# A hybrid decoder trunk: bf16 weight copies written in the first block's pass instead of the second's

**Profiler page.** The page is one execution under the profiler, slowest core; times in us unless marked ns, Lnnn a source line. Parts: engine busy times, 40 slices in busy tenths (PEclk is TensorE's granted clock), DMA queues, the critical chain, the costliest instruction groups (busy, mean ns, idle before and its releaser), DMA issues.

```text
span 1999.3 us, 33359 instructions; the slowest of 8 cores (1982.1 to 1999.3 us)
## 1 busy us (share of the span) xinstructions
PE 1814.7 (91%) x10024; PEld 828.7 (41%) x10024; DVE 1359.8 (68%) x2093; ACT 1186.3 (59%) x1838; POOL 233.6 (12%) x494
## 2 busy tenths in 40 slices
PE   5786999987889999999998998999978999999999
PEld 2333444433334444444443444444433344443444
DVE  6898577876686755777768776487665555684552
ACT  4887657745758564655767757475366444575440
POOL 1222022212100212111100111100000000000000
PEclk9998999989899999999999999999988999999999
DMA  8785687978654889999985799966413244342454
GB/s 174 141 149 127 147 161 149 192 165 191 121 130 142 168 149 210 215 229 218 241 204 184 164 215 220 234 224 213 165 57 124 95 150 151 103 152 96 134 162 145
DMA packets 112078, 330.52 MB, mean 165 GB/s; under 512 B 14752, under 2 KB 33312, under 8 KB 111904
## 3 DMA queue, kind: packets, MB, share of 16 engines
q0 software_dynamic: 31392, 113.65, 35.0%
q1 hardware_dynamic: 80512, 214.74, 33.1%
HBM read 375.60 MB, written 66.39 MB: 221 GB/s over the span
## 4 chain that ended last, share of the span: by engine, by line
PE 65%; DMA 10%; DVE 8%; issue 7%; ACT 7%; POOL 1%; SPq 0%; DVEq 0%; ACTq 0%; POOLq 0%
PE ps_ps L708 37%; PE ps_ps L911 12%; PE ps_ps L867 5%; DMA sb_Er<-er_scr 3%; DMA sb_ring_fw<-w 3%; DVE sb_maccw L1541 2%; PE ps_ps L1044 2%; DMA sb_ring_mw<-w 2%; DMA w<-sb_ring_fw 2%; PE ps_ps L703 1%; PE ps_ps L1019 1%; PE ps_ps L822 1%; PE ps_ps L1001 1%; PE ps_ps L788 1%; ACT sb_faccw L1067 1%
## 5 line engine op out<-in xcount | busy, mean ns | idle before, releaser
L708 PE MATMUL ps_ps<-sb_hF,sb_ring_fw 128*128 128x512 bf16 x2464 | 551.7, 380 | 7.9 <-DVE sb_faccw L1663 4.0
L708 PE MATMUL ps_ps<-sb_hM,sb_ring_mw 128*128 128x512 bf16 x1536 | 367.3, 386 | 27.0 <-DVE sb_maccw L1541 20.6
L708 PEld LDWEIGHTS ps_ps<-sb_hF,sb_ring_fw 128*128 128x128 bf16 x2464 | 237.1, 98 | 293.4 <-issue 20.1
L1663 DVE SCALAR_TENSOR_TENSOR sb_faccw<-ps_ps,sb_cst,sb_faccw 128x512 f32<-128x512 f32 x352 | 260.7, 748 | 104.7 <-ACT sb_faccw L1310 87.5
L911 PE MATMUL ps_ps<-sb_ring_fw,sb_uF 128*128 128x512 bf16 x1408 | 324.7, 386 | 3.7 <-DMA sb_ring_fw<-w 3.7
L1541 DVE SCALAR_TENSOR_TENSOR sb_maccw<-ps_ps,sb_cst,sb_maccw 128x512 f32<-128x512 f32 x336 | 248.7, 747 | 44.3 <-ACT sb_maccw L1143 31.3
L1310 ACT ACTIVATE sb_faccw<-ps_ps,sb_cst 128x512 f32<-128x512 f32 x176 | 135.4, 776 | 206.0 <-PE ps_ps L708 192.4
L708 PEld LDWEIGHTS ps_ps<-sb_hM,sb_ring_mw 128*128 128x128 bf16 x1536 | 144.6, 99 | 211.1 <-issue 62.4
L911 PEld LDWEIGHTS ps_ps<-sb_ring_fw,sb_uF 128*128 128x128 bf16 x1408 | 136.3, 99 | 173.3 <-issue 24.5
L1677 DVE TENSOR_TENSOR sb_uF<-sb_uF,ps_ps 128x512 bf16<-128x512 bf16 x176 | 117.5, 681 | 47.3 <-PE ps_ps L708 33.1
L1876 POOL DMA_DIRECT2D sb_ring_fw<-w x152 | 82.8, 545 | 398.8 <-PE ps_ps L708 145.4
(11 more groups left out here) (262 smaller groups left out, 2435.2 us busy)
## 6 DMA issues: line engine op xcount, KB each, us to landing
sb_ring_fw<-w POOLq DMA_DIRECT2D x152, 512.0 KB, 9.7
sb_ring_fw<-w SPq DMA_DIRECT2D x142, 512.0 KB, 3.9
w<-sb_ring_fw SPq DMA_DIRECT2D x76, 512.0 KB, 10.4
sb_ring_mw<-w SPq DMA_DIRECT2D x74, 512.0 KB, 5.8
sb_ring_mw<-w POOLq DMA_DIRECT2D x64, 512.0 KB, 9.5
w<-sb_ring_mw SPq DMA_DIRECT2D x32, 512.0 KB, 8.4
sb_Er<-er_scr SPq DMA_DIRECT2D x28, 512.0 KB, 8.5
sb_xR<-x SPq DMA_DIRECT2D x16, 512.0 KB, 6.7
```

The lines of the kernel that those rows point to most:

```text
L708: last = e.matmul(ps[:, bk, :], w[:, kc, :], src[:, kc, :], start=(kc == 0), stop=(kc == 7))
L1663: e.scalar_tensor_tensor(v, ps[:, bk, :], C(f"fcw{l}_{k}", j), v, OP.mult, OP.add).then_inc(*gtap_v.by(b, l, j, k - 1))
```

**Timings so far.**

| what | value |
|---|---|
| time, median of 3 runs | 2013.2 us (2012.26 to 2015.3) |
| the profiled execution's own time | 2000.95 us |
| its span on the slowest core | 1999.3 us (cores: 1982.1 to 1999.3) |
| TensorE busy | 1814.7 us, 91% |
| VectorE busy | 1359.8 us, 68% |
| ScalarE busy | 1186.3 us, 59% |
| mean granted TensorE clock | 0.968 to 0.974 of full speed |
| the chain that ended last | TensorE 65%, DMA 10%, VectorE 8%, issue 7%, ScalarE 7% |
| HBM read and written | 375.60 MB and 66.39 MB, 221 GB/s |

**Reference program.**

```python
for layer in range(DEPTH):                       # DEPTH = 2
    if layer < N_A_LAYERS:
        h = rms_norm(x, a_norm[i])
        x = x + mamba2_mixer(h, a_in_proj[i], ..., a_out_proj[i])   # 1024 -> 6176, 2048 -> 1024
    else:
        kv = rms_norm(x, kv_norm) @ w_kv + b_kv
        ...
        h = rms_norm(x, b_norm[i])
        q = (h @ w_q[i] + b_q[i]).reshape(b, s, ATT_Q_HEADS, ATT_HEAD_DIM)
        ...
        att = sliding_window_sink_attention(q, k_shared, v_shared, sinks[i])
        x = x + att @ w_o[i] + b_o[i]
    x = x + conv_ffn(x, f_norm[layer], f_w_in[layer], ..., f_w_down[layer])  # 1024 -> 2 x 2816 -> 1024
```

**Change tried.** A tile of the mixer or of the first FFN is now written back in block 0 and loaded as bf16 from block 1 on. Tiles of attention and of the second FFN keep block 1. All five `ORDER` strings are replaced by new ones of the same letters; they are cut here to one line.

```diff
 ORDER = {
     "PE": """
-iiiiiiiiiisiissiissisisiisiiisssssisississssissiissiisisssssiiissiiissssisiissisiiissssississiisisssissiissiiossssossoos
...
+iiiiiiiiiiiisiississiiiiiissisiissssssssssssissiiissiissssssiiissiiisisssssiissiiisssssisiissiiiisssssisissiissssssoosso
...
-COPY_PASS = {"m": 1, "f": 1}
-
-COPIED_AT = {TILE[key[1:]]: (r, j) for r in "fm" for j, key in enumerate(PLANS[r]) if key[0] == COPY_PASS[r]}
+
+def copy_block(kind, *rest):
+
+    return 0 if kind in ("dt", "in", "outp") or kind in ("fin", "fdn") and rest[0] == 0 else 1
+
+
+
+COPIED_AT = {TILE[key[1:]]: (r, j) for r in "fm" for j, key in enumerate(PLANS[r]) if key[0] == copy_block(*key[1:])}
...
     def is_cast(r, j):
-        return PLANS[r][j][0] <= COPY_PASS[r]
+        return PLANS[r][j][0] <= copy_block(*PLANS[r][j][1:])
```

More of the change, by code:

```diff
@@ L200 @@
     "PE": """
-iiiiiiiiiisiissiissisisiisiiisssssisississssissiissiisisssssiiissiiissssisiissisiiissssississiisisssissiissiiossssossoos
-sssoooooioooiooiooiffifififffifsfsiffffiifffsisisfffsiisffsiifsfsisisfsfiffisfisifsfffiisfsfsfsfsifsisfsffiifsfsisfsisfi
-sfsisffiisfssisisffsfsifsifffiisfssiissifsisfsffiiffssisfsisfisisfsfiisfssssfsfsfsfnfnnnaaaasaaaaaaaisaaaoaaaoaaaaoaaaaa
-oaaaaiaiiaaiaoaoaaoaaoaaxaaiaiaaaxaiaaaxaxsiaaaiaixaaaxiiaxxaasssixsxsiixxsisffffiifffffsfffffsfsffffffffisffffffsffffff
@@ L205 @@
[L205 to L209, removed]
@@ L210 @@
-aaxaaaxaaaaaxaaaaxaaaxaaaxffxxfffffffffffffffffffffffffffffffffffffffffffffffffffffffffffffffffffnfnfnfnffaaaaaaffaaafff
-ffffaafffffaffafffffaafaaaffafaaaafaaffaaaaffffafaafffffafafffffaffaafaafafaaafafaaafafaaaffafaaaffafaaafafaaafafaaxxxxx
-xxfxxxxfffxfffffffffffffffffffffffffffffffffffffffffffffffffffffffffffffffffffff""",
-    "ACT": """
-hhhhhhhhhhhhhhhcchhhhhhczzczzzzcssczcssczsszzzcbzbcbccssbsssggzzbzzbgbcgzzssscsggsbcbczbzbzzzzgcssssscgggccbgbzzzbbzzzcs
-ssbcgscggscgzzbzzbzczbgcbssscssgggzbczbgbzzzzbcssscssggcczbzzbzzzbggssssgsgbgbbgbhhhbgghgghhhhhhhhhhhhffffffffffffffffhh
@@ L216 @@
[L216 to L225, removed]
-    "DVE": """
@@ L227 @@
[L227 to L241, removed]
@@ L242 @@
-ffufuuufffffuufuffuuuttttdttttttttttdddttttttttttdddnndnnnnffnnffvvqfqvqfffffffuvqfuffuqfffffufuufffufuqqqqfffququqqqqqf
-fqfqqfqfqfqqqquffuqqqquaafufafufqafuffqfqqqqquufffuqfqqquuummmmmmmddmmdmdmmmmmxxxxxmxxxxxxdxdfffffddffffffufuufffffuuuff
-ffuuffffffufufufffuufffffuuufffffuuuuffuudddddddd""",
-    "POOL": """
-hhlmmmmmmmmhhmhhmssmmssmsmsmhhsfssmmssssmhhfmsmhsmshmfmsshhffsmssmssshmmhsssmhssmhmmmsssmmmmmmmlmmsffffllhmhffflmlfhmsss
-sfhmffllhfssffmsshmmmllffsssshhfmmffllmflsfmshsshmffsssshhmfmfshmfmssfmshffmmmsssshffsffssmfffffmmmhfhhfffslhhfssfssfllf
@@ L248 @@
-fffllfffffllfflfflffflfllffhfssffhfssfffffsssfhhsffsslhfhflsfflffsfllfffllfssfslsffhlfhfhflssslfflsffhsffsssffffsshfsffh
-ffffffffhffsfffhlsssffhfflslflfsflfsslfsflfflfhfflfffllssslsffhfffffsfsssffhssssllhlllsssslllllllsssssssllllllllllllllll
-llllllll""",
-    "SP": """
-xdedddededdxeeedxdddeexxvvvdvvvvevdddddveevvvveddvvvavevvdedvvvevvedtvvttvvtvvmadmvdmvvdmmeddmmmmmmmdemmedmooooedmccmmoo
-ccomxcodxxxmeccccmccccccecmdmcmcccdcecammccmeccccttmmctctmcccmmccmmcccammcccmdmmmdmcecmmcmdddmmccdcemccccmcmedccccmccmcc
@@ L254 @@
-ccmccceccccecmdcomcmmdmocoffcecoffmcmmfoofmfffdfdxffoeffxofxxffffffffmefafffffffmffffffffffffmmmmfammmmfffffffffffffffff
-fffffffffafffffffffffmfmfffffffmffffmmfaffffffffffffffffffooofffffooofffofoffffffffffffffffffoffoofooooo""",
+iiiiiiiiiiiisiississiiiiiissisiissssssssssssissiiissiissssssiiissiiisisssssiissiiisssssisiissiiiisssssisissiissssssoosso
+ssoooooioooooooioffffiiffffiffifffiffiisfsiifffsiisfsisfisffsiifsfsisiffsisffsisfisfifsfiisffsisfsifsisfsifffiisfsisfsis
+ffsisfisfffisisfsisfsfisisfsifffiisffsfsisfsifsffsisifffiisfsisfsisffsisifsnfnsssnsssnssaaaasaaaaaaaisaaaaooaaaaaoaaaaoa
@@ new lines @@
+aaaiaaiaiaaoaoaoaaoaaiiaxaaaxaaaaiaiaaaxaxsiaaaiaiaaaxxiiaxxaasssixxixsisxsiffffsiiffffisisfsfsfsifsfsisfffffiifffffffsf
+fffffiffffffffffffsffffffffisfsfsisisffffififsiffsisisfsfsiffsfisisfffififsfifsfsifffsfsiffisffsffsffffiffffsfffsffffsfs
+fffffsfffffsiffffffsiisfffffisfffisfifsfisfsfffsfisfisfffffsfsfsnnssnssnsaaaasaaaaaaaiasiaaaooaaaaaoaaaaoaaaiiaaaoaaaioa
+oaoaaaaiaiaaaaixaaaxaiaaaiaixsaaaxiaiaaaaissixaaaxaxisaaxsixxsixissxifsfsisfsfsfsffffsifsffffsfffffffiffisifffffiisfffsf
+isffsiffsffiffsiffifsssissfisisfsfiiffisisfsffsisfisfffffisiffsifffsffsifsfffffsisisfisfisffffffsfffsiffffsffsffffffffff
@@ new lines @@
+ffffffffsfffsfffsffisifffffsiffsfsfsfsfffffsfffffsfffffffsnnnnsaaaaasaaaaaaaoaaaoaaaaaaoaaaoaaaaaaaoaoaoaoaaafaaaaaaafaa
+axaaaaxaaaaaxaaaaxaaaxaaaxffxxffffffffffffffffffffffffffffffffffffffffffffffffffffffffffffffffffffnnffnnfafaaaaffffffaaf
+afaffaafaaffffaaaafaffaaaaafaafafaaaffaafffaaffafafafaaafffafaaafafaxfaaffafaaafffaafaafafaaafxxxxxfaaffaafaffxxaaffffxx
+fxfffffffxffffffffffffffffffffffffffffffffffffffffffffffffffffffffffffffffffffff""",
+    "ACT": """
+hhhhhhhhhhhhhhhcccczzzzzhhhhhhczczcczszzzzccsssccssbbbcsssbsggsggbbbzzzzzzssbscsgcsgcggbzbzbzzczzsssssccggcbgbbgzzbzzzzb
@@ new lines @@
+ccsssssggccggbzzbbzzzczssssbggcscggczbzbzzzbcczsssbssgggccgbzbbzzzzsszsssgggbbbbghhbhgghgghhhhhhhhffffffffffffffffhhhhff
+ffuhcffhcfhhhhhhccfszucsfscscfscsfbbbzsbfggcusfcscssfcggbfbbzfcbgcgsusfscfscsggfbzbfbcubcsfcssggcssfggubzbbccssbscsggcsg
+gbzbbccstbsgsgcscsggbzbbctbcsscgsgcsnnnsnngngzbnbnbnnnnnsbsnnsnsggsgbbgbqqqqlhllhlhhhggbqhgqgqhqlllhhhhlhqqllqqqqllllqqq
+lqlhlhhlhqqllppddpddhhcphhhphhddphxxxpddpcpcxpddxxxcxpddpzdpdcpxssddxcxcxsxxcxsxsszffffccbbubffbccssgsgsffsggbufzfbfbccf
+uffffuffbcffufffusffffgffgcsfssszggccbbbccbsssgsgzscggcbbffbfcfffffbcfsfsgzffsgsuffcsfcggfbbufbfcffbufffssggsfufffsfuffs
@@ new lines @@
+ucggbbzbcsctsbcstgcsgsggbbbznnnnnsngngnsnsnnnsnsnnnggbbbbqqqqllhlhlhbhhghghqhqggqqllllhhhhqqhhllqhqqqllllqqhlqlqllqqllhh
+hphhhhphpddcpcpddpcpddpcxpxdxdxpzpdxdcpxcxpxpddssccpddpxxxsddszxscxsxxxbbcbbcfsfsfscgsfsguffggbfbbfuffffgbzufcgcsfffsccu
+ffssfszfufggcffffcbffbffbcusfssbcgsgsgzbgcbbcccbsssszsggcggbcbbcscsggbffsfffsfzfsfcgbcgffbffbbuffcfsfsgguffffuffffsufffs
+fsuggfcfbbbuzbssssggsgttgnnnnnnnnnnbnnnnbnnbbqgqgqlqlgllgqqqqllllqqqqllllqqlqqlllqqqqllllfffpfpfpfddfpffpffddpffpddfpffp
+ddppddppddppddpddffffuffffuffffuffffuffffufffffuffttfffnnnnnnnnnnnnnfnnfnffffffqqqffffqlllufflfqqqqfllufqlqllflqqfllqqll
@@ new lines @@
+qqfqqllufllqfqllffppuffpddpfpddfpufpddfpuddpppddppddpxxxxxxpxxdpdddxxxxxxxxffffuffffuffffuffffuffffuffu""",
+    "DVE": """
+ehhhhhhhhhhhcccccccccccchhhhhchhhchhhhkhccccccscccccccccccccsssbccbcbsbsyyyyyysssbsbcbcbyygyysgysccycscccccccbssbbbggccc
+yyyyyssscyscccbcbccccbsbgyyyyccgcyccyssssscbccbcccbcgbsgyyyyycycsscsccccbccccbcbsbggccyycyyycysssssccbccbccbcbcgyyyyyyss
+gsbsbbsbggyyyyyyggoooooooofffhhfhhffffffffuucfffchucfhhhhchcchhchchkcchcchfufhhhhffuscuccfccfccsfcfccssscbcbbfbfuuyyyyyy
+sffcccusfcucccfcsscsfccfggbcbbfubufyyyyyyffccccscucusffcccffucscscggbsbffubfbfcucyycccyyycfysccsfccscscsffgububuguubbyyc
@@ new lines @@
+ccycscycyycstctcsscctctsgtgbttbtttttbttbtctyycydcyyccydcdssccssccccsttdbggtttbtttbbccycysycycycycccsdcccdsssdbgnngbbdbny
+ynyysnynysssnnbbbbggsvyyyyqyvqqyqvvqhggqqqqqqooqqqqqqoqqqqqqqqohqqqqqqqhqahqqqoqqqqoaaaommmomhhhhhhxchmcxmchhhmhhhmhhchc
+ccxmcxmckccmcmmsxxmccxmcxmcccxcxccxcccxssssfffffffcbfbcccbcucubffyyyfyyysfuccccusccfssffsfbbgguuffffffbbuuccfccfccufuffu
+fffuffufsfuufffufffycuufycffyfuuuuyyyccsccdssdddsggccccbbcbcbcccyyysyycyccdsdsssccgbgccbdcbdcfcbcfcffycyccysyyysffffffff
+susuffffucscfccugfbfbfccgbuuffcfccfbfuufyyysfyfyyuufffffuufsffuuffffuffusfsffuufffsuuucccuggbbtttbttttttbttttttytyyscttc
@@ new lines @@
+cytctdccttttdcyysddcccssccsggbbbbdyydyyyydsdnnnsnssnnsnbnbgbgbvyyyqyyvqvvyqqhqhggqqqqqqoqqqqoqqoqqqqqqqoqhhqqqqqqoqqqqqh
+qaqqhhqohhhaaaohohhmhhhmhchcmcchmhccccxmxcmcmccmxksmxmccccmccmccccxmccxmmxmxsxxxsscccsbbxbbcccyyyfffyycccysfffffssusufff
+sfucgbbfbffgbfuyyycuuyffyyfcfuffffuuusfccfffccuffccffuccfccuucffcffusfssusffuffugccfbccubcbfbcgyyyuycscyyccccsuussbsbgcc
+bcccbccyyyygsccyccyscsddddsscccggbbbbccyyyyccydycdcccddcsssfffsscfcbccbgcfcfbffbffffguyuyyffusfyfyccufyfffucufffffufffus
+uuffffuffuffuufffffuusfsffuuufsfggffbbbbucccuuyttysyyyytttttstttttsttdttddstttdstttttgdddgdbnnnbnnbnbnnyyyyyyvvqqqqvgvgq
@@ new lines @@
+oqqqqqqqoqqqqqqqoqqqqqqqqoqqoqaqqqqqqoqqqqooaaammmmmmmxmmmxmmxmxxmfmfmxffxxfffffffffffuufuuffffffffuuuuffffffffuuffuufff
+ufffuuuffffuffffuuuttuttuttdtttttttttdddtttttttttdddnndnnfnnnnffffffvfffvfqfuvuffqffvqquffuqffqqqquuffqqqquqqqfqfffqqqqq
+qqquffqqququfafqqqufqfqqqfqqqqffufaaamuufffmfufmumfffxmffuumffummumuummmxxxxxmmmdxdmdxdxxxxddddffffffffufufffuuffffffuuf
+ffuufffffuuufffufffffuuffuufffffuufffuuuudddddddd""",
+    "POOL": """
+lhhmmmmmmmmmhhshhmmmmsshsshfmssssmmsmhhssssmsmmssmhhffmsmsssmffhhmssshhsmmssshmsshssmmmmmlffllffffhhslflffssshlhfsflfhfs
@@ new lines @@
+sssflhflffhsssfshllffhsslsffshhsfffsshsfffhssfhsffhssffssssssffffhffhhflffhhlssfffsslfffhsssfllfhfsslffflffffllfffflllff
```

(8 more changed lines are left out.)

**Estimate beforehand.** It took TensorE, with most of the span, and nearly full DMA engines as two limits at once. Gains of 11 and 7 us less a 6 us loss made 12 us net, hence 2001 us, range 1980 to 2021.

**After the run.** New time over old: 0.990, so faster.

The change made the kernel faster: 1992.2 us (1989.3 to 1997.1, 4 runs) beside 2013.8 us of before, a ratio of 0.990 with a 95% interval of 0.988 to 0.992. A later measurement of the unedited change gave 0.991 (0.988 to 0.994). In some executions the cores of one die show a lower granted clock and the time is longer; these are left out throughout.

What follows compares the result with a forecast made beforehand.

Steps and rivals of the forecast that it cites:

- my sum: Whole kernel: 11 us and 7 us gained, 6 us lost in the fuller first mixer, 12 us net.
- the main gain: 200 to 600 us: half of VectorE's 21.5 us wait for the broadcast decay rows counted as gained, 11 us.
- the main cost: First mixer, 0 to 200 us: 6 us lost as the added copies bring the DMA share near 1.0.
- DMA time freed: Whole run: 66 loads at 1.6 instead of 3.2 us free 106 us; first mixer gains 53 us of copies.
- What of it reaches the end: Less than the freed DMA time: 12 us net; much of the 66.8 us wait for copies hidden by five ring slots.
- The strongest case against the forecast: First mixer: copies fill DMA, weights and decay rows land late; 20 us lost against 10 gained, about 2023 us; slower 0.30.
- The second block's first FFN: 800 to 1000 us: 106 us of DMA work less, of which 7 us of TensorE idle time counted as gained.
- The order: Engine order of the whole kernel: a second effect of several us, given no sign.
- One reading of the forecast: Profile stretches shown where the change acts: TensorE read as 77 to 94% busy.

**Why the prediction was right, and where its terms were off.**

**The main cause.** The gain comes from the stretch in which the second block's mixer runs beside the first FFN of the first block. It took 368 us before and 333 us after, because the mixer's tiles are loaded there as bf16 and no longer converted; the copies of the mixer that left it were replaced by those of the FFN. With only the loads of the second block turned back into converting ones, and all copies still early, this stretch took 364 us again, the stretches on both sides stayed as in the change, and the kernel lost 2% (1.010 of before instead of 0.991). With only the mixer's copies moved and the old order of the engines it took 334 us. The first block's mixer pays for it: 246 to 251 us instead of 227 to 230 us. (Before and after were traced twice each; a range here holds both pairs of traces.) The converting loads are issued by GpSimd and the bf16 loads by SyncE, and no run separates the conversion from the queue.

**Direction and time.** I forecast 2001 us and a faster kernel; 1992.2 us lies in the range of 1980 to 2021 us. The net gain was 12 us in my sum and 21.5 us on the chip. The terms were off by more than their sum: the main gain by 20 to 24 us, the main cost by 10 to 18 us the other way. That they cancelled this far was luck.

**DMA time freed.** The step that priced a converted tile at 3.2 us and a bf16 tile at 1.6 us of all DMA engines held roughly: over the run it gave 106 us saved, and the queues' shares give some 80 us. I put 53 us more into the first mixer and took 53 us from the stretch after it; the second traces show 38 us more (177 to 215 us; 168 to 221 us in the first traces) and 44 us less (306 to 262 us). The Trainium skill says in "DMA: Bandwidth & Descriptors", section "Issuing engines are not separate DMA queues", that DMAs end up on the same 16 engines whichever engine starts them. The traces agree, since the decay rows fetched by SyncE landed in 11.2 us beside GpSimd's converting loads and in 8.5 us beside bf16 loads.

**What of it reaches the end.** This is the term that was mis-sized. I counted half of VectorE's 21.5 us wait for the broadcast decay rows (decay factors that are stored to HBM and fetched back for all partitions), 11 us, as the gain of that stretch. It gained 31 to 35 us. In the second traces that wait fell from 22.6 to 1.9 us, so nearly all of it went and not half, and it was not the only one: all waits of TensorE, VectorE and ScalarE for a transfer fell from 34.7 to 2.4 us. TensorE's idle time there (mean of eight cores) fell from 57 to 24 us. TensorE itself waited only 1 to 3 us for transfers before; it waited for outputs of ScalarE and VectorE (12.0 us for one of them on the slowest core), which were late. That these were late because of the late transfers is argued from the sums and not shown step by step.

**The cost in the first mixer.** I allowed 6 us; it was 16 to 24 us. The strongest case against the forecast was that the copies fill the DMA there and delay weights and decay rows (20 us named). A loss of that size came, beside a gain three times the 10 us it was set against, but only in part that way. The new order alone, with no copies there, made this stretch 239 instead of 227 to 230 us: ScalarE writes the decay rows ten us later (42.9 instead of 32.1 us in the change, 41.6 us with the order alone). The mixer's copies alone, with the old order, cost 19 to 21 us, and there the decay rows were late as feared: fetched at 50.5 instead of 39.6 us, with VectorE waiting 11.2 us. In the change GpSimd waited 33.6 us for copies to land, but TensorE waited less than 1 us for a weight tile. How the 16 to 24 us divide between order, queue, ring slots and DMA share was not tried.

**The second block's first FFN.** I counted 7 us of gain, with the DMA share falling from 0.97. The stretch that holds it gained 2 us against the first trace of before and 8 us against the second, right in size. Saving 122 us of DMA work there (417 to 295 us, second traces) buys so little because much of it was hidden: turning its loads back into converting ones cost nothing there (460 us).

**The order.** I called it an effect of several us without a sign. It was more. The copies moved with the old order gave no gain (1.001), the new order with the old copies lost 3.2%, and both together gained 1%. The two do not add. With the mixer's copies alone moved, the new order lost 42 us in the second block's first FFN, where GpSimd waited 96 us for copies to land before it could reload ring slots; with the old order it waited 46.5 us and the stretch took 468 us, as before. So the FFN's early copies bring no gain by themselves (1.013), and the new order is fitted to them. By the stage medians the new order is worth 6 to 9 us once both copies are early, although the part after the third block's mixer is 7 to 10 us longer with it; by the ratios it is worth 1%, 21 us. These ratios come from different chips, and part of it may be the spread of the cores (below). That gap stays open.

One reading of the forecast was slightly off: TensorE was 76 to 94% busy in the stretches that it named, not 77 to 94%. Nothing hangs on it.

**What to carry to other kernels.**

Price a saved transfer by the stretch it leaves and the one it enters: moving the mixer's 33 copies alone cost 19 to 21 us in the first mixer and gave 30 to 35 us in the next stretch, and the FFN's 33 cost 23 to 28 us where they met the mixer's. Where DMA is nearly full (a share of 0.84 in the stretch that gained), look at the transfers that feed the critical chain, and add up the waits of all compute engines for transfers in that stage, not the one wait at the top: here they were 34.7 us and 35 us were gained. The main engine's idle time in that stage is a looser bound (57 us here). An order of instructions found for one placement of transfers should be searched anew with the next: neither all the copies with the old order (1.001) nor the new order with the old copies (1.032) was worth taking, and of the parts tried only the mixer's copies were (0.993).

**What was not expected of the hardware.**

The stretch of the second mixer took 332 to 342 us for anything from 199 to 262 us of DMA work, and more beyond: 364 to 379 us at 297 to 308 us of work, 391 us at 344 us. Within the new order, 58 us of DMA work less (262 to 204 us) bought nothing at all (333 us both times).

The mean of the eight cores fell by 17 us on one chip (2000.4 to 1983.1 us), and the slowest core by 22 us (2010.8 to 1989.0 us): the cores of the change lie closer together. Why was not tested.

Two cores of the change's second trace had a granted clock of 0.81 and 0.82 in the first mixer, the other six 0.89 to 0.91, and they still ended it at 247.7 and 244.5 us, inside the others' 241.0 to 252.0 us. TensorE was busy for 187 to 189 us on these two and idle for 58 to 59 us, beside 169 to 175 us and 69 to 77 us on the others. The granted clock, a mean of its two levels of 1.2 and 2.4 GHz, is not what sets that stage. "TensorE: Matmul & The Clock Gate" in the Trainium skill (section "What's actually happening") has the clock rise with activity. The means of the first traces agree, 0.95 with 61 us of TensorE idle before and 0.90 with 76 us after; the two low cores do not, since they were the least idle, and no run shows why their clock was low.
